# Reading and writing 256 token columns in lines of 16, halves in turns, last line first

### Which function is being tuned?

```python
def swiglu(h, w_gu, w_down):
    g, u = jnp.split(h @ w_gu, 2, axis=-1)      # 2048 x 11264
    return (jax.nn.silu(g) * u) @ w_down        # 5632 x 2048

# first block, for each of two layers
    h = h + mix                                  # latent attention, or a gated linear recurrence
    h = h + swiglu(rms_norm(h, norm_ffn[layer]), ffn_w_gu[layer], ffn_w_down[layer])

# second block, for each of two layers
        proj = jnp.einsum('bsd,dc->bsc', h, w_in[layer])             # 2048 x 8200
        # four kinds of attention on the parts of proj, then a gate
        x = x + jnp.einsum('bsc,cd->bsd', y, w_out[layer])           # 2048 x 2048
```

### What was edited?

A matmul whose moving operand has 256 columns now takes both that operand and its output through a view: the columns are seen as two halves of eight lines of 16 columns, and are run through as line 7 of half 0, line 7 of half 1, line 6 of half 0, and so on to line 0 of half 1. Every column is still read once and its result written at its old place. Matmuls of 272 and 264 columns, those in two halves of 128, and all in other helpers are as before. The number of matmuls, their weights, waits and order are unchanged.

```diff
+            def woven(a):
+
+                return a.rearrange("p (u j c) -> p j u c", u=2, c=16)[:, ::-1]
+
+            def stream(out, l, r, start, stop):
+
+                if r.shape[-1] == SEQ:
+                    out, r = woven(out), woven(r)
+                return pe.matmul(out, l, r, start=start, stop=stop)
...
-                            mm = pe.matmul(out, l, r, start=first and k == 0 and i == 0,
-                                           stop=last and k == kn - 1 and i == 2)
+                            mm = stream(out, l, r, first and k == 0 and i == 0, last and k == kn - 1 and i == 2)
...
-                                mm = pe.matmul(bank(2 * x + m, SEQ), w[:, k - 8, P * m:P * m + P], a[:, k, :], start=False,
-                                               stop=k == KD - 1 and i == 2)
+                                mm = stream(bank(2 * x + m, SEQ), w[:, k - 8, P * m:P * m + P], a[:, k, :], False,
+                                            k == KD - 1 and i == 2)
```

### What does the profiler show before the change?

How to read it: one execution, slowest core, us unless ns; L and a number is a source line. 1 busy time by engine, 2 the same in 40 slices (tenths; PEclk the granted TensorE clock), 3 DMA queues, 4 the chain that set the end, 5 groups by cost and what they waited for, 6 DMA issues and landing times.

```text
span 3086.6 us, 60420 instructions
## 1 busy us (share of the span) xinstructions
PE 3071.5 (100%) x25932; PEld 3040.4 (99%) x25932; DVE 1858.2 (60%) x2032; ACT 1603.2 (52%) x2085; POOL 0.2 (0%) x4
## 2 busy tenths in 40 slices
PE   9999999999999999999999999999999999999999
PEld 9999999999999999999999999999999999999999
DVE  7655555544555478765555455557667666766664
ACT  7654544333443366754443344446556665656663
POOL 0000000000000000000000000000000000000000
PEclk9999999999999999999999999999999999999999
DMA  7345555645556555565566565656656656656554
GB/s 241 116 127 177 177 177 177 197 157 174 178 178 201 155 175 174 172 201 190 192 211 196 170 196 194 216 179 172 178 171 175 173 172 192 177 172 178 172 164 149
DMA packets 530944, 551.10 MB, mean 179 GB/s; under 512 B 15472, under 2 KB 524528, under 8 KB 529648
## 3 DMA queue, kind: packets, MB, share of 16 engines
q1 hardware_dynamic: 530800, 549.00, 57.1%
HBM read 541.56 MB, written 2.10 MB: 176 GB/s over the span
## 4 chain that ended last, share of the span: by engine, by line
PE 95%; ACT 2%; DVE 2%; issue 1%; DMA 0%; SPq 0%; DVEq 0%; ACTq 0%
PE ps L675 87%; PE ps L745 2%; PE ps L1099 1%; PE ps L1011 1%; PE ps L813 1%; PE ps L1002 1%; PE ps L1019 0%; PE ps L923 0%; ACT w_hi L1127 0%; PE ps L981 0%; ACT w_hi L1134 0%; PE ps L844 0%; PE ps L818 0%; DVE w_lo L1656 0%; DMA raw<-mla_w_in_dram 0%
## 5 line engine op out<-in xcount | busy, mean ns | idle before, releaser
L675 PE MATMUL ps<-x_all,w_hi 128*128 128x256 f32 (+1 forms) x11672 | 2062.7, 281 | 7.3 <-DVE xb L2044 3.8
L675 PEld LDWEIGHTS ps<-x_all,w_hi 128*128 128x128 f32 x11672 | 1782.2, 188 | 16.7 <-issue 10.3
L675 PE MATMUL ps<-x_all,w_lo 128*128 128x256 f32 (+1 forms) x5836 | 1634.6, 280 | 0.0
L675 PEld LDWEIGHTS ps<-x_all,w_lo 128*128 128x128 f32 x5836 | 1098.2, 188 | 0.0
L1656 DVE TENSOR_TENSOR w_lo<-raw,w_hi 128x1024 fp32r<-128x1024 f32 (+3 forms) x496 | 651.0, 1314 | 547.6 <-ACT w_hi L1134 547.5
L1134 ACT ACTIVATE w_hi<-raw 128x1024 fp32r<-128x1024 f32 (+3 forms) x496 | 560.2, 1131 | 643.5 <-PE ps L675 626.5
L1650 DVE TENSOR_TENSOR w_lo<-raw,w_hi 128x1024 fp32r<-128x1024 f32 (+2 forms) x496 | 595.5, 1202 | 486.1 <-ACT w_hi L1127 482.3
L1127 ACT ACTIVATE w_hi<-raw 128x1024 fp32r<-128x1024 f32 (+2 forms) x496 | 513.3, 1037 | 367.1 <-PE ps L675 363.7
L675 PE MATMUL ps<-hid_hi,w_lo 128*128 128x272 f32 (+1 forms) x1408 | 397.4, 282 | 0.0
L675 PE MATMUL ps<-hid_hi,w_hi 128*128 128x272 f32 (+1 forms) x1408 | 397.0, 282 | 0.0
L675 PE MATMUL ps<-hid_lo,w_hi 128*128 128x272 f32 (+1 forms) x1408 | 396.5, 282 | 0.0
(11 more groups left out here) (290 smaller groups left out, 2092.4 us busy)
## 6 DMA issues: line engine op xcount, KB each, us to landing
raw<-ffn_w_gu_dram SPq DMA_DIRECT2D x176, 1024.0 KB, 5.1
raw<-w_in_dram SPq DMA_DIRECT2D x128, 1024.0 KB, 5.5
raw<-ffn_w_down_dram SPq DMA_DIRECT2D x64, 1408.0 KB, 6.5
raw<-w_out_dram SPq DMA_DIRECT2D x32, 1024.0 KB, 5.4
raw<-lru_w_in_dram SPq DMA_DIRECT2D x24, 1024.0 KB, 5.5
raw<-mla_w_o_dram SPq DMA_DIRECT2D x16, 1024.0 KB, 5.4
raw<-lru_w_o_dram SPq DMA_DIRECT2D x16, 1024.0 KB, 5.5
raw<-lru_y_gates_dram SPq DMA_DIRECT2D x8, 1280.0 KB, 5.5
```

The lines of the kernel that those rows point to most:

```text
L675: mm = pe.matmul(out, l, r, start=first and k == 0 and i == 0, stop=last and k == kn - 1 and i == 2)
```

### How long did it take before?

| | |
|---|---|
| time, median of 3 runs | 3089.37 us (3088.7 to 3090.31) |
| span of the profiled execution | 3086.6 us |
| TensorE matmul, busy | 3071.5 us, 100% of the span, 25,932 instructions |
| TensorE weight load, busy | 3040.4 us, 99% |
| VectorE, ScalarE busy | 1858.2 us (60%), 1603.2 us (52%) |
| granted TensorE clock | 1.000 |
| chain that ended last | TensorE 95%, of it line 675 87% |
| matmuls with 256 moving columns at lines 675 and 1099 | 15,348 |
| matmuls with 272 moving columns at line 675 | 8,304 |

### What did the forecast say?

TensorE was taken as the bound, through the distance between 256-column matmuls; a quarter of the 6.3 ns excess, 1.6 ns x 15,348 = 25 us, was to go, giving 3064 us, range 2990 to 3115.

### Did it help?

Run time went up by 1.7%.

| kernel | time, median | ratio to before, 95% interval |
|---|---|---|
| before | 3089.62 us (3088.7 to 3090.31, 4 runs) | |
| after | 3141.03 us (3140.95 to 3141.6, 4 runs) | 1.0168, 1.0156 to 1.0180 |

The change makes the kernel 51.4 us slower. Spread over its 15,348 matmuls that is 3.35 ns each, 8 cycles at 2.4 GHz.

The account below looks back on a forecast made before the run.

Parts of the forecast that it names:

- TensorE sets the time: Whole kernel: TensorE busy for the whole span at clock 1.00, waiting some 4 us in the largest group.
- The step that failed: 256-column matmuls: halves in turns move the address as the weight load does, removing a quarter of the excess, 25 us.
- the excess of a matmul over its 256 cycles: 256-column matmuls: 113.0 ns apart against 106.7, so 6.3 ns, partly address-dependent stalls; 97 us if all went.
- the term: All 15,348 changed matmuls: 1.6 ns saved on each, 25 us in all.
- The step to the load's addresses: 256-column matmuls: part of the 6.3 ns looks like stalls from addresses read at once by moving row and weight load.
- a floor: 128-column matmuls: also about 110 to 113 ns apart, so the weight load or a collision in it holds the distance.
- The strongest: Changed matmuls: one unhidden cycle at each of 16 line jumps, 6.7 ns each, +102 us, 3192 us; slower had chance 0.25.
- The rival of no change: Changed matmuls: the weight load alone sets the distance, time stays 3089 us; within 0.2% had chance 0.25.

### Why was the prediction wrong?

The forecast was 3064 us, 25 us faster, with 0.5 on faster; the kernel takes 3141.0 us, 51.4 us more.

**What was right.** TensorE sets the time, nothing else does, and the question is the distance from the start of one 256-column matmul to the start of the next: it went from 113.33 to 117.33 ns in the second feed-forward, at a granted clock of 1.00 in both, with the 272-column matmuls unchanged. Added up over all 256-column matmuls the distances grew by 52.5 of the 52.7 us between the two profiled executions. No wait and no transfer has a part in it.

**The step that failed.** The forecast held that the excess of a matmul over its 256 cycles (6.3 ns by its count; 6.7 ns, 16 cycles, when the two matmuls that began before the stretch are left out) is stalls where the moving row meets the load of the next weights, and that the two halves in turns, which make the moving address go at the load's pace, would take a quarter of it away. The turns do the opposite. With the turns alone (lines of 16, first to last), the form in which the address does go forward as that step says, the distance is 120.0 ns and the kernel takes 3179.4 us, 90.6 us more than straight. For going through the lines from the last to the first the forecast gave no reason; without turns that alone gives 117.8 ns and 3149.5 us. Both together give back some of it, 117.3 ns and 3141.0 us. So the excess over 256 cycles grew from 16 to 25.6 cycles. The direction of the term was wrong, and not only its size.

**The main cause.** It is the reading of the moving operand in this order. With only the reading changed and the results written straight the time is 3141.01 us, the same as with both: the writing side costs nothing. The step to the load's addresses was not borne out: with the stationary block replaced by one column read 128 times, so that the load stays at one address, straight, forward in turns and backward in turns still stand 113.3, 120.0 and 116.7 ns apart. Why the chip reads one order more slowly than another stays open.

**Why the straight order was hard to beat.** Its 113.3 ns is the faster of two paces that it shows. Taken 18 neighbours at a time, 84% of the activation and hidden-layer matmuls of 256 columns stand at 113.3 ns in the kernel before, but 7% at 117.8 ns, among them stretches with the very same matmuls on the same buffers as stretches at 113.3; with the rows moved by 32 elements it is 25% and 72%, and the kernel takes 3129.8 us. With the new order none stands at 113.3 ns. So what the change lost is the faster pace, which the straight order mostly had with its rows and weights where they lie. With the weight buffers moved by 276 elements and the rows in place the straight order is at 120.0 ns in all its long stretches of rows, and the kernel at 3190.0 us. The new order with its rows moved by the same 32 elements gained only 9 us (3132.4). The forecast took the 113.3 ns as something with slack left in it. The trace of before could have warned: matmuls on the rows of another buffer (head_hl), read in the same straight order and by the same line, were 118.1 ns apart, and a stretch of 192 on the ordinary rows, from 2451 us on, was at 117.8, so 113.3 ns was the good end of a spread. Of some twenty-five combinations of order, offset and load that were read with 256 columns, none went under 113.3 ns; the 110 to 113 ns of the 128-column matmuls, which the forecast named as a floor, is consistent with that but was not tested by itself.

**The ways to the other side.** The strongest was a cycle at each of the 16 jumps, 6.7 ns and 3192 us. Forward in turns that size is met exactly, 6.67 ns, but that is luck, and not by that mechanism: with lines of 8, 16, 32 and 64 columns, 31, 15, 7 and 3 jumps, the cost is 10.0, 6.7, 5.5 and 4.5 ns, and backward in turns with lines of 64 it is nil. The rival of no change, a distance set by the weight load alone, is excluded: with the same loads from the same places the order of the moving row changes it by 4.0 and 6.7 ns.

**Ports and lines.** The Trainium skill, TensorE: Matmul & The Clock Gate, section Step-by-step: what each phase is for, holds that the moving operand and the weight load have read ports of their own and that the load of the next weights takes no read bandwidth from the running matmul. The run with the load at one address agrees for the most part (1.1 ns or less changed with 256 columns); the run with the weight buffers moved (120.0 instead of 113.3 ns) shows that their place isn't indifferent all the same. The Trainium skill, SBUF — State Buffer, section Door 1: The DMA port swizzle, speaks of lines of 16 bytes in SBUF whose crossing costs, and of a significant slowdown for any pattern in PSUM that isn't contiguous. By the first, as we read it, runs of 16 float32 columns, four such lines each, should cost no more than the straight row; the runs here show 4.0 to 6.7 ns. By the second, the scattered writing should have cost; it cost nothing (3141.03 us against 3141.01).

**What stays open.** No rule was found that gives the distance from the order and the two addresses, and the two paces of the straight order at the same addresses show that these alone can't give it. A fixed price per jump fails on the line lengths, a meeting with the walking load fails on the load held still, and the row's address alone fails on the weight buffers moved alone. In that last run the 128-column matmuls stay 111.7 ns apart, each with a load of its own, so the load by itself did not become slower; how load and row hinder each other was not found. Nor was it tried to start the same stretch at different moments, which would show what picks its pace.

### What carries over to other kernels?

Where TensorE is busy throughout, read the distance between matmul starts in a long pure stretch and compare it with the same form elsewhere in the kernel; a spread (113.3 to 118.1 ns here) shows how much there is to lose or win, and which end the kernel stands at. Look at more than one stretch, since one without a pause can be thousands of matmuls long and shows one pace only: the same matmuls on the same buffers stood at 113.3 ns in one and at 117.8 ns in the next. Changing the order in which a moving row is read, moving its start by 32 elements, or shifting the weight buffers are levers of the same size, 1 to 3% of this kernel, and they don't add up: measure the order and the offset together. And any new small buffer laid ahead of the operands can cost as much (100 us for 276 elements) as a change to the work itself, so the addresses of moving and stationary operands are to be held fixed when something else is compared.

### What did the runs show of the hardware that was not expected?

- Straight order has two steady paces at the same addresses: 113.3 and 117.8 ns, 179 and 172 matmuls in 20 us in two neighbouring stretches of the kernel before. A stretch settles into one within a few matmuls and keeps it, the longest over 6,300 of them.
- The distances go through a short sequence that repeats for hundreds of matmuls on end; a single one can be 113 or 121 ns with the change, and the mean is the same to a hundredth: 113.33 ns (272 cycles), 116.67 (280), 117.33 (281.6), 117.78 (282.7) and 120.0 (288) with 256 columns; 226.7, 233.3 and 240.0 ns (544, 560 and 576) with 512. The columns alone would take 256 and 512.
- Forward in turns with lines of 16 costs 120.0 ns wherever it was read: activations, rows of head_hl, weights as the moving operand, rows 32 elements further on, load held at one address, and 240.0 with 512 columns. Straight, backward in turns and backward in one run were each read at more than one distance; this order was not.
- With 512 columns the order of cost turns round: backward in turns 226.7 ns, straight 233.3 ns.
- Writing the result in scattered lines of 16 columns of a PSUM bank is free: 3141.03 against 3141.01 us.
- Moving w_hi, w_lo and the table behind them by 276 elements, with every moving row in its place, costs 100.1 us, twice the change that was studied; the 128-column matmuls on the same weights stay at 111.7 ns.
